# Convolution layer of a hybrid decoder on eight cores: the order of its places, and four output blocks of the second pointwise product at once

**Profile.** One profiled execution on the slowest core, in us unless ns is written; L12 is line 12 of the kernel. 1 busy time (PEld: TensorE's weight loads), 2 busy tenths in 40 slices (PEclk: granted clock), 3 DMA queues, 4 the chain that ended last, 5 costly groups with the idle time before them and its releaser, 6 DMA issues.

```text
span 2777.7 us, 67565 instructions; the slowest of 8 cores (2755.6 to 2777.7 us)
## 1 busy us (share of the span) xinstructions
PE 2309.3 (83%) x28766; PEld 1530.6 (55%) x28766; DVE 1385.5 (50%) x2446; ACT 1071.1 (39%) x2107; POOL 443.8 (16%) x478
## 2 busy tenths in 40 slices
PE   3889997666888669899876679998899987667999
PEld 2656653466255457466446635566656545663566
DVE  4655257455445865634664545315553474454531
ACT  2364144355331034632544542214552344453321
POOL 1100012311214520000331121100000033112100
PEclk7989998889699989899987968999999988896999
DMA  9729215900286383560663025817364167102721
GB/s 187 114 40 134 50 25 99 142 4 4 47 122 106 112 159 49 77 106 1 107 97 59 4 48 73 111 43 148 47 105 80 16 106 108 34 4 47 107 34 42
DMA packets 172231, 208.28 MB, mean 75 GB/s; under 512 B 12028, under 2 KB 137212, under 8 KB 171011
## 3 DMA queue, kind: packets, MB, share of 16 engines
q0 software_dynamic: 151312, 170.40, 40.3%
q1 hardware_dynamic: 20627, 33.55, 4.1%
HBM read 353.08 MB, written 16.58 MB: 133 GB/s over the span
## 4 chain that ended last, share of the span: by engine, by line
PE 67%; DVE 10%; issue 8%; DMA 7%; ACT 6%; SPq 1%; POOL 1%; DVEq 0%; ACTq 0%; POOLq 0%
PE pp L571 14%; PE pp L587 14%; PE pp L782 9%; PE pp L455 4%; PE pp L426 4%; DMA ring<-w_in 3%; PE pp L1042 3%; PE pp L689 2%; PE pp L726 2%; DMA AR<-swkv 2%; PE pp L524 2%; PE pp L711 2%; PE pp L362 1%; PE pp L697 1%; PE pp L1122 1%
## 5 line engine op out<-in xcount | busy, mean ns | idle before, releaser
L571 PE MATMUL pp<-AR,ring 128*128 128x320 bf16 (+2 forms) x3072 | 463.4, 314 | 16.4 <-DMA ring<-w_in 15.6
L587 PE MATMUL pp<-AR 128*128 128x384 bf16 (+2 forms) x3072 | 471.4, 313 | 0.0
L782 PE MATMUL pp<-AR 64*64 64x64 bf16 x13200 | 316.4, 205 | 161.5 <-issue 113.9
L571 PEld LDWEIGHTS pp<-AR,ring 128*128 128x128 bf16 x3072 | 302.7, 99 | 176.3 <-issue 23.8
L782 PEld LDWEIGHTS pp<-AR 64*64 64x64 bf16 x13200 | 292.1, 121 | 179.5 <-issue 177.5
L587 PEld LDWEIGHTS pp<-AR 128*128 128x128 bf16 x3072 | 301.0, 98 | 155.5
L1836 DVE TENSOR_TENSOR AR<-pp,AR 128x384 bf16<-128x384 f32 (+2 forms) x384 | 199.6, 522 | 260.6 <-ACT AR L1310 260.0
L1166 ACT ACTIVATE sq<-hT 128x384 bf16<-128x384 f32 (+2 forms) x240 | 111.4, 490 | 527.6 <-DVE hT L1842 430.3
L1310 ACT ACTIVATE AR<-pp 128x384 f32<-128x384 f32 (+2 forms) x384 | 177.4, 462 | 299.4 <-PE pp L571 266.7
L2077 DVE TENSOR_TENSOR AR<-pp,AR 128x512 bf16<-128x512 f32 x165 | 111.3, 690 | 176.8 <-PE pp L782 173.8
L1842 DVE TENSOR_TENSOR hT<-pp,hT 128x384 f32<-128x384 f32 (+2 forms) x96 | 49.9, 520 | 288.7 <-PE pp L587 288.4
(11 more groups left out here) (288 smaller groups left out, 3499.8 us busy)
## 6 DMA issues: line engine op xcount, KB each, us to landing
AR<-w_out POOLq DMA_DIRECT2D x48, 1024.0 KB, 18.4
ring<-w_in POOLq DMA_DIRECT2D x48, 1024.0 KB, 11.5
ring<-w_pw POOLq DMA_DIRECT2D x24, 512.0 KB, 8.4
ring<-w_k POOLq DMA_DIRECT2D x12, 1024.0 KB, 9.3
ring<-w_r POOLq DMA_DIRECT2D x12, 1024.0 KB, 11.7
ring<-w_v POOLq DMA_DIRECT2D x12, 1024.0 KB, 9.2
AR<-xp SPq DMA_DIRECT2D x15, 512.0 KB, 7.0
y_p<-AR SPq DMA_DIRECT2D x15, 512.0 KB, 10.5
```

What stands on the lines that cost most here:

```text
L571: m = e.matmul(ps[b][:, 0:n], wt[:, k, fi * 128:(fi + 1) * 128], hnb[:, k, c0:c0 + n], k == 0, k == 7)
L587: m = e.matmul(ps[b][:, 0:n], wo[:, f, o * 128:(o + 1) * 128], hid[t][:, f, 0:n], f == 0, f == 31)
L782: m = e.matmul(ps[bank][q, j * 64:(j + 1) * 64], l[q, j, :], r[q, j, :], pi == 0, pi == len(pairs) - 1)
```

**Timings so far.**

- median of 3 runs: 2778.29 us (2776.57 to 2778.66)
- profiled execution, its own time: 2779.26 us
- its span on the slowest core (core 5): 2777.7 us; all cores 2755.6 to 2777.7 us
- mean granted TensorE clock of the cores: 0.894 to 0.901
- TensorE products, busy: 2309.3 us (83%)
- VectorE, ScalarE, GpSimd, busy: 1385.5 us (50%), 1071.1 us (39%), 443.8 us (16%)
- chain that ended last: TensorE 67%, VectorE 10%, issue 8%, DMA 7%, ScalarE 6%
- second pointwise product (L524), 384 products: 81.5 us busy, 354 ns each

**Computes.**

```python
u = h @ w_pw1 + b_pw1
u = u[..., :D_MODEL] * jax.nn.sigmoid(u[..., D_MODEL:])      # D_MODEL = 1024
full = jnp.concatenate([buf, u], axis=1)
c = depthwise_conv(full, w_dw, width 31) + b_dw
mu = mean(c); var = mean(square(c - mu))                      # over the 1024 channels
cn = (c - mu) * rsqrt(var + LN_EPS) * ln_g + ln_b
out = silu(cn) @ w_pw2 + b_pw2
h = h + out
h = h + square(relu(rmsnorm(h) @ w_mlp_in)) @ w_mlp_out       # 1024 -> 4096 -> 1024
# then layer 1: RWKV-7 time mixing, and its MLP
```

**Change tried.** The 16 places come in another order: blocks 6 and 7 of tile 0 ahead of blocks 6 and 7 of tile 1, so that tile 0 has its last place two places ahead of the end. Buffers and banks that went by the tile now go by the place. The second pointwise product works on output blocks 0 to 3 of a tile together, input block by input block, and then on blocks 4 to 7 one by one. The last place is evicted amid tile 0's SiLU; tile 1's statistics are started there as well. The odd blocks of tile 1 are copied out by VectorE. The order around it on the engines changes with it.

```diff
+SEQ = [(j, t) for j in range(6) for t in range(2)] + [(6, 0), (7, 0), (6, 1), (7, 1)]
+POS = {jt: s for s, jt in enumerate(SEQ)}
 # TensorE
-                j, t = s // 2, s % 2
+                j, t = SEQ[s]
...
-            for t in range(2):
-                back(t, 7 if t else 0)
-                for o in range(8):
-                    i = t * 8 + o
-                    (wait for bank i % 4)
-                    for k in range(8):
-                        if o == 0:
-                            if t == 0 and k < 7:
-                                back(0, k + 1)
-                            w.wait_ge(*at("c_hb", g, t, k))
-                        m = e.matmul(ps[b][:, 0:n], wt[:, k, ...], hnb[:, k, c0:c0 + n], k == 0, k == 7)
-                    m.then_inc(*sig("p2_mm", g, i))
-                    if t == 0:
-                        if o >= 1:
-                            back(1, o - 1)
-                    elif o < 4:
-                        nrm(1, g, 0, 2 * o, TT[0][1]); nrm(1, g, 0, 2 * o + 1, TT[0][1])
-                    else:
-                        nrm(1, g, 1, o - 4, n)
+            def bank_free(i):
+                if i < 2: wait c_glu(15)
+                elif i < 4: wait c_ev(15)
+                else: w.wait_ge(*at("p2_res", g, i - 4))
+            def first_four(t):
+                for k in range(8):
+                    if k < 7 and t == 0:
+                        back(0, k + 1)
+                        if k == 0:
+                            lsum(15)
+                    elif 1 <= k < 5:
+                        back(1, 3 + k)
+                    if k == 0:
+                        for o in range(4):
+                            bank_free(t * 8 + o)
+                    w.wait_ge(*at(*hb(g, t, k)))
+                    for o in range(4):
+                        m = e.matmul(ps[o][:, 0:n], wt[:, k, o * 128:(o + 1) * 128], hnb[:, k, c0:c0 + n], k == 0, k == 7)
+            def last_four(t):
+                for o in range(4, 8):
+                    i = t * 8 + o
+                    bank_free(i)
+                    for k in range(8):
+                        m = e.matmul(ps[i % 4][:, 0:n], wt[:, k, ...], hnb[:, k, c0:c0 + n], k == 0, k == 7)
+                    m.then_inc(*sig("p2_mm", g, i))
+                    if t == 0:
+                        back(1, o - 4)
+                    elif o < 6:
+                        for k in range(4 * o - 16, 4 * o - 12):
+                            nrm(1, g, 0, k, TT[0][1])
+            back(0, 0)
+            first_four(0); last_four(0); first_four(1); last_four(1)
 # ScalarE
+            stats(0); rstd(0)
             table(SET_SI)
             for k in range(9):
                 if k < 8: silu(0, k)
                 if k >= 1: h_ev(0, k - 1)
+                if k == 1: evict(15)
+                if k == 4: stats(1)
             table(SET_LE)
-            stats(1)
+            rstd(1)
             table(SET_SI)
             for k in range(9):
                 if k < 8: silu(1, k)
-                if k >= 1:
+                if k >= 1 and k % 2 == 1:
                     h_ev(1, k - 1)
 # VectorE
             for k in range(8):
                 norm(0, k)
+                if k == 1: csum(15)
             var(1)
-            for k in range(12):
+            for k in range(11):
                 if k < 8: norm(1, k)
                 if 3 <= k < 11: res(0, k - 3)
+                if k in (5, 7): h_ev(1, k - 4)
+            h_ev(1, 5); h_ev(1, 7)
             for o in range(8):
                 res(1, o)
-                if o >= 1: nrm_hn(1, g, 0, o - 1, ...)
+                for k in ((), (), (), (), (), (0, 1), (2, 3, 4), (5, 6, 7))[o]: nrm_hn(1, g, 0, k, ...)
```

More of the change, by code:

```diff
@@ L31, with hb, place_ago @@
 TT = ((0, 384), (384, 320))
+SEQ = [(j, t) for j in range(6) for t in range(2)] + [(6, 0), (7, 0), (6, 1), (7, 1)]
+POS = {jt: s for s, jt in enumerate(SEQ)}
+def hb(g, t, k):
+    return ("cld.c_hb" if t == 1 and k % 2 else "c_hb", g, t, k)
+def place_ago(s):
+    j, t = SEQ[s]
+    return POS[(j - 1, t)]
 def tile_m(g, t):
@@ L429, in sel @@
             def sel(s):
-                t = s % 2
+                j, t = SEQ[s]
                 h = TT[t][1] // 2
@@ L433, in sel @@
                 if g == 0 and t == 0:
-                    w.wait_ge(*at("dvm.c_pad", s // 2))
+                    w.wait_ge(*at("dvm.c_pad", j))
                 if s >= 2:
@@ L437, in sel @@
                 else:
-                    w.wait_ge(*at("nrm_ln", 0, g, t))
+                    w.wait_ge(*at("nrm_ln", 0, g, s))
                 for q in range(2):
                     for ph in range(2):
-                        m = e.matmul(ps[6 + t][ph * 64:(ph + 1) * 64, q * h:(q + 1) * h], identb[:, q * 64:(q + 1) * 64], uT[:, t, ph * h:(ph + 1) * h], True, True)
+                        m = e.matmul(ps[6 + s % 2][ph * 64:(ph + 1) * 64, q * h:(q + 1) * h], identb[:, q * 64:(q + 1) * 64], uT[:, s % 2, ph * h:(ph + 1) * h], True, True)
                 m.then_inc(*sig("c_sel", g, s))
             def taps(s, a=0, b=2):
-                j, t = s // 2, s % 2
+                j, t = SEQ[s]
                 c0, n = TT[t]
@@ L449, in taps @@
                 w.wait_ge(*at("c_x", g, s))
-                if j > 0:
+                if s >= 2:
                     w.wait_ge(*at("cae.c_ev", g, s - 2))
@@ L479, in back @@
                 if k >= 2:
-                    w.wait_ge(*at("c_hb", g, t, k - 2))
+                    w.wait_ge(*at(*hb(g, t, k - 2)))
                 elif t == 0:
-                    w.wait_ge(*at("c_x", g, 15))
+                    w.wait_ge(*at("c_x", g, 14 + k))
                 else:
@@ L495, in conv @@
                     sel(s - 1)
[L496 to L500, removed]
+                if s >= 2 and s < 18:
                     taps(s - 2)
-                if s >= 3 and s != 17:
+                if s >= 3 and s < 18:
                     lsum(s - 3)
-            for t in range(2):
-                c0, n = TT[t]
-                back(t, 7 if t else 0)
-                for o in range(8):
-                    i = t * 8 + o
[L509 to L515, removed]
-                    else:
-                        w.wait_ge(*at("p2_res", g, i - 4))
-                    wt = ringv(pn)
-                    for k in range(8):
-                        if o == 0:
-                            if t == 0 and k < 7:
-                                back(0, k + 1)
-                            w.wait_ge(*at("c_hb", g, t, k))
-                        m = e.matmul(ps[b][:, 0:n], wt[:, k, (o % 4) * 128:(o % 4) * 128 + 128], hnb[:, k, c0:c0 + n], k == 0, k == 7)
@@ new lines, in bank_free @@
+            def bank_free(i):
+                if i < 2:
+                    w.wait_ge(*at("c_glu", g, 15))
+                elif i < 4:
+                    w.wait_ge(*at("cae.c_ev", g, 15))
+                else:
+                    w.wait_ge(*at("p2_res", g, i - 4))
+            def first_four(t):
+                c0, n = TT[t]
+                pn = NPC * g + 4
+                w.wait_ge(*at(ringk(pn), pn))
+                wt = ringv(pn)
+                for k in range(8):
[11 more added lines that the diff above has]
+                        m = e.matmul(ps[o][:, 0:n], wt[:, k, o * 128:(o + 1) * 128], hnb[:, k, c0:c0 + n], k == 0, k == 7)
+                        if k == 7:
+                            m.then_inc(*sig("p2_mm", g, t * 8 + o))
@@ L525, in conv @@
+            def last_four(t):
+                c0, n = TT[t]
+                pn = NPC * g + 5
+                w.wait_ge(*at(ringk(pn), pn))
+                wt = ringv(pn)
+                for o in range(4, 8):
+                    i = t * 8 + o
+                    bank_free(i)
+                    for k in range(8):
+                        m = e.matmul(ps[i % 4][:, 0:n], wt[:, k, (o - 4) * 128:(o - 3) * 128], hnb[:, k, c0:c0 + n], k == 0, k == 7)
                     m.then_inc(*sig("p2_mm", g, i))
@@ L535, in conv @@
+            back(0, 0)
+            first_four(0)
+            last_four(0)
+            first_four(1)
+            last_four(1)
+            for k in range(8):
                 nrm(1, g, 1, k, TT[1][1])
@@ L537, in conv @@
                 src, nr = (g32s, 16) if g == 0 else (g32p, 30)
-                w.wait_ge(*at("c_hb", g, 1, 7))
+                w.wait_ge(*at(*hb(g, 1, 7)))
                 for h in range(2):
@@ L1208, in gate @@
                     w.wait_ge(*at("c_glu", g, s - 2))
-                w.on(e.activation(sgt[:, t, 0:n], ps[1][:, 0:n], AF.Sigmoid, bias=cv(R_BPW1 + 1, j))).then_inc(*sig("c_sg", g, s))
+                w.on(e.activation(sgt[:, s % 2, 0:n], ps[1][:, 0:n], AF.Sigmoid, bias=cv(R_BPW1 + 1, j))).then_inc(*sig("c_sg", g, s))
             def x_ev(s):
-                j, t = s // 2, s % 2
+                j, t = SEQ[s]
                 c0, n = TT[t]
@@ L1215, in x_ev @@
                 if j >= 2:
-                    w.wait_ge(*at("c_tap", g, 2 * (j - 2) + 1))
```

(80 more changed lines are left out.)

8 lines of the change are left out of this document (2 added, 6 removed).

**Outcome.** Change in run time: +2.4%.

| | before | changed |
|---|---|---|
| median | 2778.47 us (4 runs) | 2850.47 us (4 runs) |
| ratio, with 95% interval | | 1.0235 (1.0151 to 1.0318) |
| profiled execution, its own time | 2779.26 us | 2831.72 us |
| its span, slowest core | 2777.7 us (core 5) | 2830.2 us (core 6) |
| mean of the spans of the eight cores | 2764.5 us | 2820.8 us |

The median of 2850.47 us is the middle of four executions (2831.72, 2838.18, 2862.77 and 3041.69 us), the two longest of which had a lower granted clock on one die; the ratio leaves these two out and rests on 2831.72, 2838.18 and a fifth of 2859.27 us. The kernel was timed a second time with nothing altered (last experiment): ratio 1.0227 (1.0184 to 1.0270).

The account below looks back on a forecast made before the run. Between last tap and MLP, TensorE waits on norm, silu and turn-back, three times per run. A cycle of waits delays the MLP 6, 14 or 19 us a group; 18 to 57 us, likeliest near 39, gives 2817 us, range 2795 to 2840.

Parts of the forecast that it names:

- The first turn-back: Tile 0's start after the last tap: statistics ready two places early, so its turn-back begins about 4.5 us sooner.
- the late eviction: Last place evicted amid tile 0's SiLU: costs 1.5 us of the roughly 4.5 us sooner start.
- Outputs 0 to 3: Tile 0's second pointwise product, four outputs fed per input block: finished at about 2010 to 2015 us.
- Output 4: Tile 0's fifth output on TensorE: waits for bank 0, freed by res(0,0) behind norm(1,3), until about 2016 to 2021 us.
- Outputs 4 to 7: Tile 0's last four outputs: one at a time, rounds near 6 us; 20 to 26 us until tile 1's product.
- the mixed case: TensorE's clock between low and high: the MLP starts at about 2061 us, 14 us later than before.
- low case: TensorE's clock low: the MLP starts at about 2066 us, 19 us later per group, 57 us over three groups.
- The rest of the norm: Between tile 1's outputs and the MLP: the remaining norm work takes 3.4 us.
- Tile 1's eight outputs: Tile 1's second pointwise product on TensorE: its outputs take about 14 to 18 us.
- the four terms: Last tap to MLP: wait until output 4, then 20 to 26 us, tile 1's 14 to 18, final norm 3.4.
- The way to the other side: Tile 1's turn-backs not held by banks: about 5 us saved a group, giving 2763 us; chance of faster 0.05.

**Why the prediction had the right mechanism and too small a sum.**

The main cause of the measured outcome: with the second pointwise product's first four outputs done together and tile 1's turn-backs placed behind the last four, TensorE, ScalarE and VectorE wait for each other in a ring, once per output. TensorE holds an output back until the residual addition of the output four before it has freed the PSUM bank. VectorE has that addition in its program behind a normalisation of tile 1, whose buffer waits for a SiLU on ScalarE, which waits for a turn-back that stands on TensorE right behind the output before the held one. In one group, waits of 5.96 us ahead of output 4 (the entry to the ring, behind four normalisations of tile 1), 3.06, 2.76 and 3.06 us ahead of outputs 5 to 7, and 4.73 us ahead of tile 1's product, were new. Moving the additions ahead on VectorE, and nothing else, brought the kernel from 1.0235 times the time before to 0.9966 times (2761.96 us), and the stretch between the last tap and the MLP from 67.2 to 46.4 us, with 49.8 us before the change. Opening the ring at its other end (turn-backs ahead of the outputs) gave 52.4 us and a ratio of 1.0040. About 7 us of the 17.4 us that a group lost hang on the low TensorE clock that came with the waits.

The prediction gave 2817 us with a range of 2795 to 2840 us. The profiled execution took 2831.72 us, the median of the runs was 2850.47 us, outside of the range. The forecast loss was 39 us; the traces show 52.3 us in the three stretches. Point by point:

- The first turn-back was to start about 4.5 us sooner, less 1.5 us for the late eviction. It stood 6.87 us behind the last tap product before and 2.9 us after: 4.0 us sooner. With the product's order undone and all else kept, the group gained 2.4 us (47.4 us), where 3.0 us were forecast. Right within 1 us; the eviction's cost was not measured alone.
- Outputs 0 to 3 were to be finished 14 to 19 us behind the last tap; it was 16 us. Right. The comparison beside it misreads the kernel before: the row of nine products that ends at 2015.9 us holds the last product of output 0 and all eight of output 1, so output 0 was finished by about 2013.2 us (an estimate, a ninth of that row). No term of the sum rests on it.
- Output 4 was to start at 2016 to 2021 us, which is 20 to 25 us behind the last tap: 21.9 us. Right.
- Outputs 4 to 7 were to run one at a time, in rounds near 6 us with the low clock: 6.2, 5.9 and 6.2 us. From output 4's start to tile 1's product it was to be 20 to 26 us: 26.0 us at half clock. With the waits filled by idle products, the clock at 1.00, it took 20.5 us. Both ends of the estimate were met.
- The step that failed is the choice between them. The prediction expected the low clock in the rounds, and still took the mixed case, between low and full clock at 14 us a group, as the likeliest (three times that is 42 us, of which it took 39); its own low case, 19 us a group, gave 57 us in all, and the upper ends of its own terms (25, 26, 18 and 3.4 us behind the last tap) add up to 21 us a group and not 19. The traces show the low clock in every round of the four outputs, and 17.4 us a group (67.2 less 49.8), 52.3 us in all. The products there took 2.72 us, those of the four-output part 0.81 to 1.49 us for four. Filling the waits with idle products, which raised the clock to 1.00, took 7.2 us a group off the loss.
- The rest of the norm, taken at 3.4 us, was under-sized: from the last output product (2092.2) to the MLP (2097.91) it was 5.7 us. The last residual addition now stands behind five normalisations for the MLP on VectorE and starts at 2095.07, so the last square comes late, and its sum on TensorE waits for it. Tile 1's eight outputs, taken at 14 to 18 us, took 14.4 us. Right.
- The group read for the sum (core 5, group 2, 51.2 us before) was among the longest of 24; their mean was 49.8 us. Working from one group made the loss 1.4 us a group too small. In the traced group of the changed kernel the four terms were 21.9, 26.0, 14.4 and 5.7 us, where the middles of the forecast ones are 22.6, 23, 16 and 3.4 us: the clock in the rounds and the rest of the norm are what the sum lacked (3.0 and 2.3 us), and the two others came out 0.7 and 1.6 us below it.
- The way to the other side, 2763 us if the turn-backs were not held by the banks, is what the kernel with the additions ahead did: 2761.96 us, with 3.4 us a group gained and not 5. That the two numbers nearly agree is in part luck, as this kernel was timed on a chip where the kernel before took 2772.53 us and not 2778.

The 52.3 us of the three stretches match the 52.5 us between the two profiled executions. The ratio (2.35% is about 65 us) is higher, and it goes by the slowest core of each execution. Averaged over the eight cores, the three executions behind it had spans of 2820.8, 2822.3 and 2830.7 us. In the longest, of 2859.27 us, cores 4 and 5 took 2857.7 and 2855.8 us at granted clocks of 0.873 and 0.879, and the six others at most 2831.7 us at 0.887 or more. The kernel timed again gave 1.0227, again with one execution in which a single core stood out (2843.0 us). What lengthens single cores is open.

The Trainium skill, "TensorE: Matmul & The Clock Gate", Part 1, gives the array two clock levels, 1.2 GHz when it has been idle and 2.4 GHz once busy. The traces agree: eight products of 384 columns took 2.72 us behind waits of about 3 us and 1.46 us where the same waits were filled. The same page of the Trainium skill, in its section "Architectural detail: the array is 16× 32×32, not 1× 128×128", has ScalarE's and VectorE's queues as strict first-in first-out. The trace agrees: the residual addition of output 0 started at 2051.05, right behind the fourth normalisation of tile 1, though its sum had been complete since 2045.8.

**What to carry to other kernels.**

Before an instruction is moved on one engine, write down for each buffer or bank who frees it, and what stands ahead of that instruction in the freeing engine's program; if the chain leads back to something behind the waiting instruction's predecessor, every step becomes a full round trip. Taking several outputs at once uses up all banks at one moment, so their evictions must come first in the evicting engine's order. In this kernel the place of eight additions decided whether the same change cost 2.3% or gained 0.3%.

**What the runs showed of the hardware.**

- Short waits between short pieces of work went with a clock that stayed at half. In the changed kernel, behind a wait of 5.96 us, waits of 2.8 to 3.1 us alternated with 3.1 us of work, and the eight products of an output took 2.72 us in every one of the four rounds. Products without use in those waits kept the clock at 1.00 and saved 7.2 us a group: more work made the kernel faster.
- When TensorE had four products a step to do (0.81 to 1.49 us) and not one, the clock rose within the first steps. Before, one product a step (0.48 us each, 0.35 us idle) ran at half clock for about 10 us. With four outputs at once and the additions ahead the stretch was 46.4 us, with one output at a time 47.4 us; these two kernels also differ in VectorE's order, so it is not shown that the denser products are the cause.
